# Two mixer blocks and a mixture of experts on one core: tensors laid out anew, and when the first expert weights are asked for

## The chip, the cores and the metric

The kernel runs on one core of one Trainium2 chip. The metric is the time of one execution on the device in microseconds; the median of the runs shown is compared. Engines are named as in the profile: PE (TensorE's matmuls), PEld (its weight loads, beside the matmuls), DVE (VectorE), ACT (ScalarE), POOL (GpSimd) and SP (SyncE, which here issues nearly all transfers).

## What is computed

256 tokens of 1024 features pass three parts, all in float32:

```python
x = first_block(x, ...)              # two hybrid layers (RG-LRU beside sparse attention)
h = rms_norm_2(x, norm_mix_w)        # second block
p = h @ w_in
y_mix = concat(rwkv7_mixer(p[..., :RW_COLS], ...), fox_mixer(p[..., RW_COLS:], ...))
x = x + y_mix @ w_out
h = rms_norm_2(x, norm_ffn_w)
x = x + hierarchical_moe(h, ...)     # 64 experts of width 512, two for each token
# each expert: hid = silu(xblk @ w_gate[e]) * (xblk @ w_up[e]);  y = hid @ w_down[e]
```

Every expert's three matrices are read, 2 MB each: 192 loads.

## The kernel before

The program has three parts. `layers_part` computes the first block, `mixer_part` the second block's mixers and its output projection, `experts_part` the router and the experts. The last two share one block of instructions: each engine runs through the mixer's and then the experts' instructions, in the order written out by hand, and waits for semaphores.

**Memory.** There are six weight slots of 16 KB per partition, and a work region that holds the mixer's tensors and whose first three rooms of slot size, and a lone room behind them (from column `EXTRA`), take expert weights once their tensors are dead. `expert_slots` (L2236 and around) gives three buffers each for gate, up and down: gate in slots 0 and 5 and region room 0, up in slots 1 and 2 and region room 1, down in slots 4 and 3 and region room 2. The lone room takes the first up weights; up 3 goes into slot 1 at once.

**The mixer's units.** After the projections (L1460, until about 411 us of the span) PE works through a fixed list of items, `ORDER`: turning tensors (L1631: TA, TV, TK, TB), products of the chunked recurrence on tiles of 32 and 64 rows and columns (L1663 to L1684), attention's part of the output for the second token tile (L1696), the writes (WRITES, two passes: L1784 and L1800), the gates GA (L1791), the state's chunk products (L1819 to L1823) and the reads of the state (L1832 to L1864). Then come the output projection (`out_fox` L1905, `out_rwkv` L1909), the router's logits (L1936), and the experts. SP asks for the first expert loads between them (`load_first_experts`, L2251), each behind a wait for the work that frees its room:

```python
sp.wait_ge(S["rkv_done"], 6)
load_first_experts(sp, a, mem, (("gate", 0),))
sp.wait_ge(S["chunk_made"], 1)
load_first_experts(sp, a, mem, (("up", 3),))
```

Then come up 0 behind `y_added` 3, down 0, gate 1 and gate 2 behind `y_made`, up 2 behind `y_transposed`, up 1 behind `out_done` 3 and down 1 behind `out_done` 4.

Down 2 follows as the first instruction of the experts' part on SP. So ten expert loads are asked for before expert 0 begins.

**The experts.** PE computes for expert e: gate (L2522, 32 matmuls of 128x128 in four column groups, each in two records), up (the same line), down of the expert before (L2535), the gates' turn, and the combination into PSUM (L2552). During the first four experts it also sorts the tokens (L2512). `rest_of_pass` on SP (L2344) asks for the rest in one order: gate 3 in two halves (L2347 behind half of gate 0, L2349 behind all of it), then gate e, up e, down e-1 (L2332, L2337, L2342), each behind the use that frees its buffer. SP works its list in order: a wait holds back all that stands behind it.

Of the kernel before, what the change touches and what calls it, by code (L numbers as in the profile page):

```python
# [23 lines left out]
P = 128  # L24
# [152 lines left out]
def layers_part(nc, ctx, a, mem, psum, const):  # L177
# [51 lines left out]
        yb_ready yb_transposed ybt_ready out_done x_added dve_step pool_step first_ss first_step first_rstd zeroed""".split()  # L229
# [39 lines left out]
    with nc.Block() as block:  # L269

        @block.sync
        def _(sp):
# [5 lines left out]
            def load_kw(l):  # L278
                kw = chunk(KW_S, NKW)
                sp.dma_start(kw[:, :, 0:256], win[l, :, COL_KW:COL_NG].rearrange("(p c) n -> p c n", c=KC))\  # L280
                    .then_inc(loaded[KW_S], 16)
                sp.dma_start(kw[:, :, 256:NKW], win[l, :, COL_BR:N_IN].rearrange("(p c) n -> p c n", c=KC))\
                    .then_inc(mem["br_loaded"], 16)

            def load_w1(l):
                for v, name in enumerate(("cmp_w1_k", "cmp_w1_v")):
                    sp.dma_start(w1_c[:, v], a[name][l].rearrange("(l p) h -> p l h", p=P)).then_inc(mem["w1_loaded"][v], 16)

            def load_small(l):

                sp.dma_start(gain[:, 0], shape(a["q_norm_g"][l:l + 1], P, HD)).then_inc(mem["small_in"], 16)
                sp.dma_start(gain[:, 1:3], shape(a["k_norm_g"][l:l + 1, 1:3], P, 2, HD)).then_inc(mem["small_in"], 16)
                sp.dma_start(gain_c, shape(a["k_norm_g"][l:l + 1, 0], P, HD)).then_inc(mem["small_in"], 16)
                for v, n in enumerate(("cmp_w2_k", "cmp_w2_v")):
                    sp.dma_start(w2[:, v], a[n][l]).then_inc(mem["small_in"], 16)
                for v, n in enumerate(("rg_wr", "rg_wi")):
                    for u in range(2):
                        r = slice(64 * u, 64 * u + 64)
                        sp.dma_start(wri[r, v, :, r], a[n][l].rearrange("(i u) c d -> u c i d", u=2)[u]).then_inc(mem["small_in"], 16)

            def load_tokens(m):
                sp.dma_start(X[:, m * D:(m + 1) * D], a["x"][0, m * P:(m + 1) * P]).then_inc(mem["x_in"][m], 16)

            load_tokens(0)
            sp.dma_start(mem["const"][:, :], a["constants"][:, 0:mem["const"].shape[1]]).then_inc(mem["const_in"], 16)
            load_tokens(1)
            sp.dma_start(norm_g, a["norm_g"].rearrange("l (p c) -> p l c", c=KC)).then_inc(mem["norm_in"], 16)
            w_query = win[0, :, COL_Q:COL_KC].rearrange("(p c) n -> p c n", c=KC)
            sp.dma_start(chunk(Q_S, 512)[:, 0:KC // 2], w_query[:, 0:KC // 2]).then_inc(mem["query_half_in"], 16)
            sp.dma_start(chunk(Q_S, 512)[:, KC // 2:], w_query[:, KC // 2:]).then_inc(loaded[Q_S], 16)  # L310
            for l in range(DEPTH):
                at = l * NROWS
                sp.dma_start(rows[at + ROW_CONV:at + ROW_CB], a["conv_w"][l].rearrange("k (i p) -> (k i) p", p=P)).then_inc(mem["rows_in"], 16)
                for r, n in ((ROW_CB, "conv_b"), (ROW_BR, "rg_br"), (ROW_BI, "rg_bi"), (ROW_LAM, "rg_lambda")):
                    sp.dma_start(rows[at + r:at + r + 4], a[n][l].rearrange("(i p) -> i p", p=P)).then_inc(mem["rows_in"], 16)
                for r, n in ((ROW_PEK, "cmp_pe_k"), (ROW_PEV, "cmp_pe_v")):
                    sp.dma_start(rows[at + r:at + r + LP], a[n][l].rearrange("(l t) d -> l (t d)", t=2)).then_inc(mem["rows_in"], 16)
# [36 lines left out]
        def _(pool):  # L354
# [6 lines left out]
            pool.wait_ge(mem["const_in"], 16)  # L361
# [25 lines left out]
        def _(act):  # L387
# [4 lines left out]
            for m in range(MT):  # L392
                act.wait_ge(mem["x_in"][m], 16)
# [133 lines left out]
        def _(pe):  # L527
            pe.wait_ge(mem["const_in"], 16)
# [10 lines left out]
            for l in range(DEPTH):  # L539
# [30 lines left out]
                if l == 0:  # L570
                    for c in range(KC):
                        if c % 4 == 0:
                            pe.wait_ge(S["ht_ready"], c // 4 + 1)
                            pe.wait_ge(mem["query_half_in"] if c == 0 else loaded[Q_S], 16)
# [5 lines left out]
                if l == 0:  # L580
                    query(1)
                    pe.wait_ge(mem["rows_in"], 16 * 7 * DEPTH)
# [15 lines left out]
                pe.wait_ge(mem["br_loaded"], weights)  # L598
# [17 lines left out]
                for i in range(CT):  # L616
                    if i == 2:
                        pe.wait_ge(S["z_ready"], was("z_ready") + 1)
                        pe.wait_ge(S["qk_copied"], was("qk_copied") + 12)
                        pe.wait_ge(mem["w1_loaded"][0], weights)  # L620
# [81 lines left out]
                pe.wait_ge(mem["w1_loaded"][1], weights)  # L702
# [7 lines left out]
                pe.wait_ge(mem["small_in"], weights * 9)  # L710
# [100 lines left out]
        def _(dve):  # L811
            dve.wait_ge(S["zeroed"], 5)
            for m in range(MT):
                dve.wait_ge(mem["x_in"][m], 16)
# [20 lines left out]
            dve.wait_ge(mem["norm_in"], 16)  # L835
            for m in range(MT):
                take_features(0, m)
            for l in range(DEPTH):
                was, lam, params = before(l), lam_both[:, :, l], params_both[:, l]
                dve.wait_ge(mem["small_in"], (l + 1) * 16 * 9)  # L840
# [235 lines left out]
def mixer_part(nc, ctx, block, a, mem, psum, layout, first, second):  # L1076
# [58 lines left out]
    state = view(qk_flat[:, 0:NCH * CT * HD], NCH, CT, HD)  # L1135
# [13 lines left out]
    def blocks(flat, i):  # L1149
# [24 lines left out]
        y_transposed yrt_ready out_done x_added dve_step pool_step""".split()  # L1174
# [39 lines left out]
    def _(sp):  # L1214
# [1624 lines left out]
```

## Time and profile before

| | |
|---|---|
| median of 3 runs | 1422.87 us (1422.43 to 1426.5) |
| profiled execution: span, first to last instruction | 1421.1 us |
| PE busy | 1071.9 us, 75% |
| DVE, ACT, POOL busy | 341.4, 218.0, 65.3 us |
| moved by DMA | 463.37 MB, mean 326 GB/s |
| chain that ended last | DMA 54%, PE 21%, rest of the shares under 2% each |

The profiled execution's time is known by its span; 1.8 us of the median lie around it. In a chain row the columns are start, duration and what it was; "issue" is time in which an engine waited for nothing that the profile shows. A window row gives its length, then the busy time of each engine with its count of instructions, the granted TensorE clock (1.00 is 2.4 GHz, 0.50 is 1.2 GHz), the busy share of the 16 DMA engines and GB/s. A row of the DMA queues gives packets, MB and share of the 16 engines; queue 1 carries SP's transfers, queue 8 instructions.

### The profile page before, as it was taken

To read this page: it belongs to the slowest core of one execution; us is meant where nothing else is said; L and a number is where in the kernel's file an instruction comes from. 1 tells how busy PE (TensorE), PEld (TensorE's weight loads), DVE (VectorE), ACT (ScalarE), POOL (GpSimd) and SP (SyncE) were. 2 spreads that over 40 slices of the span, in tenths; PEclk is the share of its full clock that TensorE was granted. 3 is DMA by queue.
4 is the path that set the end of the run, shared out by engine and by line. 5 is a ranking of instruction groups with operands and counts; after the bars stand their busy time and mean duration, and the time that the engine had idled before them with its cause. 6 is when DMAs were issued, how large, how long until landed. Compare 5 with 4: busy or idle time off the path is not lost.

```text
span 1421.1 us, 34626 instructions
## 1 busy us (share of the span) xinstructions
PE 1071.9 (75%) x15426; PEld 767.1 (54%) x15426; DVE 341.4 (24%) x971; ACT 218.0 (15%) x598; POOL 65.3 (5%) x115
## 2 busy tenths in 40 slices
PE   7999999999998999765656656665655665665665
PEld 4776577646886677644444444444444444544443
DVE  2563156312673451111101111110111101011111
ACT  1172117301432112000000000000000000000001
POOL 1100010001011100000000000000000000000000
PEclk9999999999999999988888888889888889889888
DMA  8852245133130799999999999999999999999997
GB/s 286 284 169 73 92 164 192 31 134 121 63 117 4 296 370 429 428 431 429 432 429 430 431 429 431 430 431 429 431 431 430 430 431 429 430 431 430 429 429 328
DMA packets 69328, 463.37 MB, mean 326 GB/s; under 512 B 14837, under 2 KB 18326, under 8 KB 44438
## 3 DMA queue, kind: packets, MB, share of 16 engines
q1 hardware_dynamic: 65088, 459.77, 78.5%
q10 hardware_dynamic: 4182, 2.74, 0.7%
q8 instruction: 46, 0.75, 0.2%
q14 instruction: 12, 0.10, 0.0%
HBM read 461.45 MB, written 1.05 MB: 325 GB/s over the span
## 4 chain that ended last, share of the span: by engine, by line
DMA 54%; PE 21%; issue 1%; DVE 1%; ACT 0%; POOL 0%; SPq 0%; POOLq 0%; DVEq 0%
DMA weight_slots<-in_exp_w_down_dram 54%; PE bank L2535 5%; PE bank L1460 3%; PE bank L2522 2%; PE bank L1475 1%; PE bank L2512 1%; PE bank L1455 1%; PE bank L1909 1%; PE bank L1696 1%; PE bank L2552 1%; PE bank L1677 0%; PE bank L1554 0%; PE bank L1684 0%; PE bank L2498 0%; PE bank L1631 0%
## 5 line engine op out<-in xcount | busy, mean ns | idle before, releaser
L2522 PE MATMUL bank<-weight_slots,work_region 128*32 128x128 f32 x5120 | 182.0, 302 | 114.6 <-DMA weight_slots<-in_exp_w_up_dram 94.5
L2522 PEld LDWEIGHTS bank<-weight_slots,work_region 128*32 128x32 f32 x5120 | 157.1, 121 | 141.2 <-DMA weight_slots<-in_exp_w_up_dram 104.7
L2535 PE MATMUL bank<-weight_slots,work_region 128*32 128x256 f32 x1376 | 118.1, 496 | 94.3 <-DMA weight_slots<-in_exp_w_down_dram 91.0
L2522 PE MATMUL bank<-work_region 128*32 128x128 f32 x2560 | 89.1, 298 | 60.0 <-DMA work_region<-in_exp_w_up_dram 51.3
L2535 PEld LDWEIGHTS bank<-weight_slots,work_region 128*32 128x32 f32 x1376 | 59.5, 135 | 137.5 <-issue 108.4
L2522 PEld LDWEIGHTS bank<-work_region 128*32 128x32 f32 x2560 | 76.6, 119 | 73.0 <-DMA work_region<-in_exp_w_up_dram 56.4
L2446 ACT COPY work_region<-bank 128x256 f32<-128x256 f32 x64 | 23.8, 373 | 597.3 <-PE bank L2535 597.3
L2708 DVE TENSOR_SCALAR work_region<-work_region 128x128 f32<-128x128 f32 x128 | 38.5, 343 | 287.2 <-PE bank L2543 287.2
L548 PE MATMUL bank<-weight_slots,normed_features 128*128 128x512 f32 (+2 forms) x272 | 92.7, 497 | 0.0
L2719 DVE TENSOR_TENSOR work_region<-work_region,bank 128x128 f32<-128x128 f32 x64 | 23.9, 373 | 278.3 <-PE bank L2522 278.3
L2535 PE MATMUL bank<-work_region 128*32 128x256 f32 x672 | 55.8, 484 | 44.4 <-DMA work_region<-in_exp_w_down_dram 43.7
L2552 PE MATMUL bank<-work_region 32*128 32x256 f32 x1024 | 80.9, 433 | 5.4 <-ACT work_region L2446 0.5
L2716 DVE SCALAR_TENSOR_TENSOR work_region<-work_region,bank 128x128 f32<-128x128 f32 x64 | 18.4, 288 | 221.9 <-ACT work_region L2432 221.9
L548 PEld LDWEIGHTS bank<-weight_slots,normed_features 128*128 128x128 f32 x272 | 51.2, 190 | 36.1 <-issue 31.6
L2552 PEld LDWEIGHTS bank<-work_region 32*128 32x128 f32 x1024 | 51.4, 208 | 25.6 <-ACT work_region L2446 22.6
L2535 PEld LDWEIGHTS bank<-work_region 128*32 128x32 f32 x672 | 28.8, 133 | 65.1 <-issue 46.4
L2396 POOL COPY work_region<-work_region 128x256 f32 x60 | 24.1, 402 | 815.7 <-PE bank L2522 775.9
L2432 ACT ACTIVATE work_region<-bank 128x128 f32<-128x128 f32 x64 | 17.8, 278 | 208.4 <-PE bank L2522 208.4
L1460 PE MATMUL bank<-normed_features,weight_slots 128*128 128x256 f32 x224 | 49.4, 380 | 0.0
L1460 PEld LDWEIGHTS bank<-normed_features,weight_slots 128*128 128x128 f32 x224 | 42.2, 190 | 5.6
L554 PE MATMUL bank<-normed_features,weight_slots 128*128 128x256 f32 x192 | 43.5, 381 | 0.0
L554 PEld LDWEIGHTS bank<-normed_features,weight_slots 128*128 128x128 f32 x192 | 35.9, 190 | 6.0 <-issue 0.8
(441 smaller groups left out, 1212.1 us busy)
## 6 DMA issues: line engine op xcount, KB each, us to landing
weight_slots<-in_exp_w_gate_dram SPq DMA_DIRECT2D x42, 2048.0 KB, 41.5
weight_slots<-in_exp_w_up_dram SPq DMA_DIRECT2D x42, 2048.0 KB, 40.8
weight_slots<-in_exp_w_down_dram SPq DMA_DIRECT2D x42, 2048.0 KB, 40.4
work_region<-in_exp_w_up_dram SPq DMA_DIRECT2D x22, 2048.0 KB, 41.0
work_region<-in_exp_w_gate_dram SPq DMA_DIRECT2D x21, 2048.0 KB, 41.5
work_region<-in_exp_w_down_dram SPq DMA_DIRECT2D x21, 2048.0 KB, 40.5
weight_slots<-in_w_in_dram SPq DMA_DIRECT2D x15, 2048.0 KB, 11.4
weight_slots<-in_w_out_dram SPq DMA_DIRECT2D x6, 2048.0 KB, 8.0
```

The source lines that it names most:

```text
L548: mm = nc.tensor.matmul(out, ht[:, c, m * P:(m + 1) * P], w[:, c, cols], start=c == 0, stop=c == KC - 1)
L554: mm = nc.tensor.matmul(out, w[:, c, cols], ht[:, c, :], start=c == 0, stop=c == KC - 1)
L1460: mm = nc.tensor.matmul(out, w[:, c, cols], ht[:, c, :], start=c == 0, stop=c == KC - 1)
L2396: nc.gpsimd.tensor_copy(xt[b], x_sorted[:, :, bass.ds(at, BLK)]).then_inc(Q["xt_ready"], 1)
L2432: nc.scalar.activation(th, B[4][:, 0:P], ACT.Tanh, scale=0.5).then_inc(Q["gate_tanh"], 1)
L2446: nc.scalar.copy(y, B[7][:, 0:256]).then_inc(Q["y_ready"], 1)
L2522: mm = nc.tensor.matmul(B[bank][BLK * j:BLK * (j + 1), 0:P], x[:, c], w[u][:, c, j * P:(j + 1) * P], start=c == 0, stop=c == KC - 1, tile_ ...
L2535: mm = nc.tensor.matmul(B[7][BLK * j:BLK * (j + 1), 0:256], hidt[u][:, BLK * k:BLK * (k + 1)], w_down[u][:, k, j * 256:(j + 1) * 256], sta ...
L2552: mm = nc.tensor.matmul(B[j][:, m * 256:(m + 1) * 256], sgt[u][r, m], y[r], start=False, stop=True, skip_group_check=True, tile_position=( ...
L2708: ins = V.tensor_scalar(sel_gate[:, m], const("slot_of"), p, g, ALU.is_equal, ALU.mult)
L2716: V.scalar_tensor_tensor(th, th, 1.0, B[4][:, 0:P], ALU.add, ALU.mult).then_inc(Q["hid_half"], 1)
L2719: V.tensor_tensor(by_row(hid), in_order(th), in_order(B[5][:, 0:P]), ALU.mult).then_inc(Q["hid_ready"], 1)
```

## The change

- In the mixer, tensors of the units get other places: `state` lies where `a_` was, the tokens' values `vtok` in the room of `lora_w` and in the tail of the raw projections, `wu` and `reads` in slot 5 behind `SLOT`.
- `w_out_2` is loaded by rows (attention's half, then the recurrence's half) instead of by columns; the first slot is free after attention's products.
- SP asks for up 0 after item TK1, down 0 after the first pass of the writes, gate 1 (now in the lone room) after GA1, gate 2 after the second chunk's decay is added, gate 4 (now in slot 5) after the y of both tiles is made, up 1 after attention's products, up 2 as before, and down 1 and down 2 after the last output product. Up 0 lies in slot 1.
- Four of the eight chunks of gate 3's weights go into dead rooms of the router's weights, the constants and the first token tile, in three pieces: after the logits, after the second tile is normed, after the tokens are seeded into PSUM. Two further pieces follow each quarter of gate 0, then up 3 in two halves behind half and all of up 0.
- Gate 4 is no longer loaded in the loop's first round. POOL's clearing of the sorted tokens' pad waits for gate 1 instead of up 0.
- Ten semaphores move from the whole program to the first part (not shown).

```diff
-    am, wu = room45(MT, NH, P), room45(MT, 2, NH, HD)
-    solve_in = room45(2, MT, NH, CHUNK)
+    am, solve_in = room45(MT, NH, P), room45(2, MT, NH, CHUNK)
+    inverse_t, spare = room45(MT, NH, CHUNK), room45(MT, NH, CHUNK)
+    assert room45.at[0] == SLOT
+    wu = room45(MT, 2, NH, HD)
     reads = room45(2, CT, T)
     a_, rx = reads[:, 0], reads[:, 1]
-    inverse_t, spare = room45(MT, NH, CHUNK), room45(MT, NH, CHUNK)
-    vtok = view(ps[:, 0:4].rearrange("p i t -> p (i t)"), MT, RW)
+    vtok = [lora_w, raw_flat[:, 12 * (T + 1):12 * (T + 1) + RW]]
...
-    state = view(qk_flat[:, 0:NCH * CT * HD], NCH, CT, HD)
+    state = view(a_.rearrange("p i t -> p (i t)"), NCH, CT, HD)
...
-        for h in range(2):
-            sp.wait_ge(S["rkv_done"], 2 * (h + 1))
-            dst = slot[:, WO2_S[h], :].rearrange("p (k n) -> p k n", k=KC)
-            sp.dma_start(dst, wout[0, :, h * 512:(h + 1) * 512].rearrange("(k p) n -> p k n", p=P)).then_inc(loaded[WO2_S[h]], 16)
+        for half, s in enumerate(WO2_S):
+            sp.wait_ge(S["rkv_done"], 2 * (half + 1))
+            dst = slot[:, s, :].rearrange("p (k n) -> p k n", k=CT)
+            rows_of = wout[0, (1 - half) * 512:(2 - half) * 512, :]
+            sp.dma_start(dst, rows_of.rearrange("(k p) n -> p k n", p=P)).then_inc(loaded[s], 16)
         sp.wait_ge(S["rkv_done"], 6)
         load_first_experts(sp, a, mem, (("gate", 0),))
-        sp.wait_ge(S["chunk_made"], 1)
-        load_first_experts(sp, a, mem, (("up", 3),))
-        sp.wait_ge(S["bonus_ready"], MT)
-        sp.wait_ge(S["y_added"], 3)
+        sp.wait_ge(S["item_made"], ORDER.index("TK1") + 1)
         load_first_experts(sp, a, mem, (("up", 0),))
+        sp.wait_ge(S["half_made"], 2 * MT)
+        load_first_experts(sp, a, mem, (("down", 0),))
+        sp.wait_ge(S["item_made"], ORDER.index("GA1") + 1)
+        load_first_experts(sp, a, mem, (("gate", 1),))
+        sp.wait_ge(S["g_taken"], 2)
+        load_first_experts(sp, a, mem, (("gate", 2),))
         sp.wait_ge(S["y_made"], MT)
-        load_first_experts(sp, a, mem, BEHIND_UNITS)
+        load_first_experts(sp, a, mem, (("gate", 4),))
+        sp.wait_ge(S["attention_out"], 1)
+        load_first_experts(sp, a, mem, (("up", 1),))
         sp.wait_ge(S["y_transposed"], MT)
         load_first_experts(sp, a, mem, (("up", 2),))
-        for i in range(2):
-            sp.wait_ge(S["out_done"], 3 + i)
-            load_first_experts(sp, a, mem, BEHIND_OUT[i:i + 1])
+        sp.wait_ge(S["out_done"], 4)
+        load_first_experts(sp, a, mem, (("down", 1), ("down", 2)))
...
+PARTS = ((2, 3), (3, 4), (0, 2))
+def gate3_rooms(mem):
+    return [view(mem["router"][:, 0:DE], 1, DE), view(mem["old_const"], 1, DE), view(mem["x"][:, 0:D], 2, DE)]
+def load_gate3_part(sp, a, mem, i):
+    first, last = PARTS[i]
+    src = a["exp_w_gate_2"][0, 3].rearrange("(p c) n -> p c n", c=KC)
+    sp.dma_start(gate3_rooms(mem)[i], src[:, first:last]).then_inc(mem["gate_parts_in"], 16)
...
         def rest_of_pass():
             src = into(3, "exp_w_gate_2").rearrange("a (p c) n -> p (a c) n", c=KC)
-            sp.wait_ge(Q["gate_half"], 1)
-            sp.dma_start(w_gate[0][:, 0:KC // 2], src[:, 0:KC // 2]).then_inc(mem["gate_half_in"], 16)
-            sp.wait_ge(Q["gate_done"], 1)
-            sp.dma_start(w_gate[0][:, KC // 2:], src[:, KC // 2:]).then_inc(gate_in[0], 16)
-            with sp.Fori(0, ROUNDS - 1) as k:
+            for i in range(2):
+                sp.wait_ge(Q["gate_part"], i + 1)
+                sp.dma_start(w_gate[0][:, 2 * i:2 * i + 2], src[:, 4 + 2 * i:6 + 2 * i]).then_inc(mem["gate_parts_in"], 16)
+            src = into(3, "exp_w_up_2").rearrange("a (p c) n -> p (a c) n", c=KC)
+            sp.wait_ge(Q["up_half"], 1)
+            sp.dma_start(w_up[0][:, 0:KC // 2], src[:, 0:KC // 2]).then_inc(mem["up_half_in"], 16)
+            sp.wait_ge(Q["up_done"], 1)
+            sp.dma_start(w_up[0][:, KC // 2:], src[:, KC // 2:]).then_inc(up_in[0], 16)
+            for e in range(4, 4 + NBUF):
+                if e > 4:
+                    load_gate(e, e - 2, e % NBUF)
+                load_up(e, e - 2, e % NBUF)
+                load_down(e - 1, e - 3, (e - 1) % NBUF)
+            with sp.Fori(1, ROUNDS - 1) as k:
...
-        load_first_experts(sp, a, mem, AT_EXPERTS)
+        sp.wait_ge(mem["logits_made"], 1)
+        load_gate3_part(sp, a, mem, 0)
+        sp.wait_ge(mem["xn_made"], MT)
+        load_gate3_part(sp, a, mem, 1)
+        sp.wait_ge(S["seeded"], 1)
+        load_gate3_part(sp, a, mem, 2)
         rest_of_pass()
...
         def one_pass():
-            pool.wait_ge(Q["up_done"], 1)
+            pool.wait_ge(Q["gate_done"], 2)
...
+        pe.wait_ge(loaded[WO2_S[1]], 16 * (DEPTH * 2 + 2))
         pe.wait_ge(S["yrt_ready"], 1)
```

## Rows read from the trace of the kernel before

**Rows 1.** The page, whole span in 40 slices: GB/s
```profile
GB/s 286 284 169 73 92 164 192 31 134 121 63 117 4 296 370 429 428 431 429 432 429 430 431 429 431 430 431 429 431 431 430 430 431 429 430 431 430 429 429 328
```

**Rows 2.** The chain that ended last, 592 to 676 us
```profile
592.10 40.34 DMA weight_slots<-in_exp_w_down_dram
...
636.00 40.35 DMA weight_slots<-in_exp_w_down_dram
```

**Rows 3.** Timeline of SP's queue: start, duration, issuing line, load
```profile
468.66 0.34 SPq L2251 DMA_DIRECT2D weight_slots<-in_exp_w_up_dram  x1
475.31 0.33 SPq L2251 DMA_DIRECT2D work_region<-in_exp_w_up_dram  x1
...
480.81 0.43 SPq L2251 DMA_DIRECT2D work_region<-in_exp_w_gate_dram  x1
...
502.76 0.36 SPq L2251 DMA_DIRECT2D work_region<-in_exp_w_down_dram  x1
519.77 0.33 SPq L2347 DMA_DIRECT2D weight_slots<-in_exp_w_gate_dram  x1
520.64 0.56 SPq L2349 DMA_DIRECT2D weight_slots<-in_exp_w_gate_dram  x1
...
536.72 0.33 SPq L2332 DMA_DIRECT2D work_region<-in_exp_w_gate_dram  x1
```

**Rows 4.** Windows ahead of expert 0, core 0
```profile
512.00:516.00 4.00, 2.44 (x20) 2.33 (x21) 2.90 (x14) 0.00 (x0) 0.00 (x0) 1.00 0.99 426
516.00:520.00 4.00, 4.00 (x77) 3.88 (x79) 3.72 (x13) 1.17 (x2) 0.23 (x1) 1.00 0.29 119
```

**Rows 5.** The chain that ended last, the units, 432 to 463 us
```profile
432.75 1.63 issue
...
436.86 1.72 PE bank L1696 x4
...
442.01 0.65 issue
...
446.34 3.78 PE bank L1696 x4
...
461.38 1.93 PE bank L1791 x8
```

**Rows 6.** A window from one of PE's stalls to the next
```profile
426.62:430.36 3.74, 2.45 (x127) 2.22 (x127) 1.50 (x4) 0.75 (x2) 0.00 (x0) 1.00 0.02 4
```

**Rows 7.** The page, DMA queues over the span: the instructions' queue
```profile
q8 instruction: 46, 0.75, 0.2%
```

**Rows 8.** DMA queues, 476.5 to 482.1 us
```profile
q1 hardware_dynamic: 127, 1.98, 92.1%
```

**Rows 9.** DMA queues, 482.1 to 483.1 us
```profile
q8 instruction: 1, 0.02, 5.9%
```

**Rows 10.** DMA queues, 440.2 to 441.5 us
```profile
q8 instruction: 1, 0.02, 5.3%
```

**Rows 11.** DMA queues, 465 to 470.2 us
```profile
q8 instruction: 2, 0.03, 2.3%
```

**Rows 12.** Timeline of DVE, 471 to 482 us
```profile
471.47 0.42 DVE L2138 TENSOR_TENSOR normed_tokens<-bank,work_region 128x256 f32<-128x256 f32 x1 [1.60 <-ACT normed_tokens L1435]
...
480.68 0.76 DVE L2164 TENSOR_REDUCE work_region<-bank 128x4 f32<-128x256 f32 x2
```

**Rows 13.** Timeline of PE's weight loads, 476 to 479 us
```profile
477.66 0.54 PEld L1841 LDWEIGHTS bank<-work_region,weight_slots 64*64 64x64 f32 x27 [1.18 <-issue]
```

**Rows 14.** Timeline of PE, 479 to 486 us
```profile
480.10 3.70 PE L1905 MATMUL bank<-weight_slots,work_region 128*128 128x512 f32 x8 [0.18 <-DVE work_region L2173]
484.02 0.66 PE L1900 MATMUL bank<-const_rows,work_region 128*128 128x128 f32 x4 [0.22 <-DVE work_region L2180]
```

**Rows 15.** Windows with the granted clock, core 0
```profile
441.88:445.30 3.42, 1.47 (x128) 1.25 (x128) 0.00 (x0) 1.33 (x3) 0.00 (x0) 1.00 0.02 5
...
476.00:479.40 3.40, 1.92 (x87) 1.65 (x81) 3.07 (x9) 0.00 (x0) 0.00 (x0) 1.00 0.90 284
```

More of the change, by code:

```diff
@@ L1395, in _ @@
         take(am[:, 1, :, 0:HD], "TA1", NH, HD)
-        whole(vtok[:, 0], "TV0")
-        whole(vtok[:, 1], "TV1")
+        whole(vtok[0], "TV0")
+        whole(vtok[1], "TV1")
         for m in range(MT):
@@ L1588, in _ @@
         weigh(5)
-        w_out = [slot[:, s, :].rearrange("p (k n) -> p k n", k=KC) for s in WO2_S]
+        w_attention, w_recurrent = [view(slot[:, s, :], CT, D) for s in WO2_S]
+        columns = [slice(h * 512, (h + 1) * 512) for h in range(2)]
         made = [0]
@@ L1693, in fox_half @@
                 pe.wait_ge(S["yft_ready"], m + 1)
-                pe.wait_ge(loaded[WO2_S[h]], 16 * (DEPTH * 2 + 2))
+                pe.wait_ge(loaded[WO2_S[0]], 16 * (DEPTH * 2 + 2))
             for k in ks:
-                mm = nc.tensor.matmul(out[:, :], yft[:, k, m * P:(m + 1) * P], w_out[h][:, 4 + k, :], start=k == 0, stop=k == 3)
+                mm = nc.tensor.matmul(out[:, :], yft[:, k, m * P:(m + 1) * P], w_attention[:, k, columns[h]], start=k == 0, stop=k == 3)
             return mm
@@ L1914, in _ @@
         turn_y(0)
-        out_fox(0, 1)
+        out_fox(0, 1).then_inc(S["attention_out"], 1)
+        pe.wait_ge(loaded[WO2_S[1]], 16 * (DEPTH * 2 + 2))
         pe.wait_ge(S["yrt_ready"], 1)
@@ L2382, in _ @@
                 load_first_experts(sp, a, mem, ALL_FIRST)
+                for i in range(len(PARTS)):
+                    load_gate3_part(sp, a, mem, i)
                 rest_of_pass()
@@ L2514, in gather_sorted, with into_hidden, chunks_of, gate3_chunks @@
                 mm.then_inc(Q["sorted_made"], 1)
-        def into_hidden(x, u, bank, w, done, halves=False):
-            for c in range(KC):
-                if halves and c % 4 == 0:
+        def into_hidden(x, bank, chunks, done, first_rows=False, parts=None, every=0):
+            for c, w in enumerate(chunks):
+                if first_rows and c % 4 == 0:
                     pe.wait_ge(Q["rows_taken"], c // 4 + 1)
                 for j in range(4):
-                    mm = nc.tensor.matmul(B[bank][BLK * j:BLK * (j + 1), 0:P], x[:, c], w[u][:, c, j * P:(j + 1) * P],
+                    mm = nc.tensor.matmul(B[bank][BLK * j:BLK * (j + 1), 0:P], x[:, c], w[:, j * P:(j + 1) * P],
                                           start=c == 0, stop=c == KC - 1, tile_position=(0, BLK * j))
-                if halves and c == KC // 2 - 1:
-                    mm.then_inc(Q["gate_half"], 1)
+                if parts and (c + 1) % every == 0 and c < KC // 2:
+                    mm.then_inc(parts, 1)
             mm.then_inc(done, 1)
+        def chunks_of(w):
+            return [w[:, c] for c in range(KC)]
+        def gate3_chunks():
+            rooms, chunks = gate3_rooms(mem), [None] * KC
+            for (first, last), weights in zip(PARTS, rooms):
+                for c in range(first, last):
+                    chunks[c] = weights[:, c - first]
+            for c in range(4, KC):
+                chunks[c] = w_gate[0][:, c - 4]
+            return chunks
         def down(e, u, use, last=False):
@@ L2560, in step @@
             x = first_xt[:, :, e * BLK:(e + 1) * BLK] if first else xt[b]
-            pe.wait_ge(gate_in[b], use * 16)
-            if first and e == 3:
-                pe.wait_ge(mem["gate_half_in"], 16)
+            if first and e == 1:
+                pe.wait_ge(mem["lone_in"], 16)
+            elif first and e == 3:
+                pe.wait_ge(mem["gate_parts_in"], 16 * (len(PARTS) + 2))
+            else:
+                pe.wait_ge(gate_in[b], use * 16)
             if tail:
@@ L2744, in rest_of_pass @@
             dve.sem_clear(pass_sems)
-            for weights in gate_in + up_in + down_in + [mem["lone_in"], mem["gate_half_in"]]:
+            for weights in gate_in + up_in + down_in + [mem["lone_in"], mem["gate_parts_in"], mem["up_half_in"]]:
                 dve.sem_clear(weights)
@@ L2793, in program @@
         }
-        for n in ("rows_in", "small_in", "br_loaded", "norm_in", "rows2_in", "router_in", "route_ready", "const_in", "query_half_in", "logits_made", "gate_half_in"):
+        mem["const"], mem["old_const"] = mem["all_const"][:, 0:first], mem["all_const"][:, P:P + DE]
+        assert layout["ident"] == (0, P) and first <= P + DE
+        for n in ("rows2_in", "router_in", "route_ready", "logits_made", "gate_parts_in", "up_half_in", "xn_made"):
             mem[n] = sem(n)
```

136 lines of the change are left out of this document (68 added, 68 removed).

## The prediction

> **What bounds the kernel now.** I read the page's slices first. From slice 16, some 550 us into the span, to the end DMA moves 428 to 432 GB/s without a break [rows 1]; ahead of that it is often idle, and from about 426 to 462 us it moves 4 GB/s. The chain that ended last says the same of the second half: it is the arrival of expert weights, one wait of 40 us behind the other, and from one to the next, nine loads further on, 43.90 us pass [rows 2]. A load of 2.10 MB thus takes 4.88 us, at 430 GB/s. So the time is set by two things: when this unbroken stream begins, and how many of the 192 loads have landed ahead of it. PE sets the first, as expert 0 cannot begin before the units and the router are done; rooms set the second.
>
> Then SP's queue [rows 3] and the windows ahead of expert 0 [rows 4]. SP has asked for ten loads by 502.76. They keep DMA full (0.99) until 516, and the next four microseconds are 0.29 busy. The eleventh load (gate 3) is asked for at 519.77 and 520.64. DMA thus stands empty some 3 to 4 us, for want of rooms, not of requests.
>
> Last the units themselves, where PE is the chain [rows 5]. What the reader is to see there is the word issue: 1.63 us at 432.75, 0.65 us at 442.01, where PE waits for no engine. Between the ends of two such stalls stand 127 matmuls and 127 weight loads [rows 6], with two waits 256 instructions. The page's queue 8 brought 46 packets with 0.75 MB [rows 7], 16 KB each, or 64 bytes for each of 256 instructions. So PE's program comes in blocks over the same DMA engines, and PE outruns it where tiles are small.
>
> **The change, part by part.** *Half a load ahead.* Three pieces of gate 3, 1.05 MB, go where DMA is empty. Down 1 and down 2 are asked for at 502.3 and 502.8 still; alone on DMA they land by about 514, and the pieces, 2.4 us, behind them. At 430 GB/s that is **-2.4 us**. The two later pieces begin after a quarter of gate 0 instead of half; half to whole is 0.87 us [rows 3], so a quarter is worth **-0.4 us**. Bounds: 0, if the stream is held up elsewhere, and -4, the whole empty stretch. Will DMA run dry after it? Gate 5 is asked for at 536.72 whatever happens; up to there SP asks for 3.5 loads instead of 4, 17.1 us. The flow starts at 521.2 (519.3, and the 1.9 us by which a load on its own, 6.8 us as shown below, is longer than 4.88), so it lasts until 538.3. That holds, by a little.
>
> *Five loads beside the units.* For DMA's account they are worth **nothing**: the last of the ten is asked for when it was, and all ten land before 517 in either kernel. Moved tensors, the order of w_out's rows, POOL's clearing of the pad and PE's one new wait I cost at nothing. PE's and DVE's order stays; the pad waits for one product of PE more, under cover of the sorting, which POOL must await anyway and which lasts until expert 3 (without that cover it would be those 2 us); the new wait is for weights asked for ahead of the units.
>
> *What these loads do to PE's program.* While up 0's data flows, 476.5 to 482.1, queue 1 has 92% of the engines and queue 8 nothing [rows 8]; a block comes as soon as it ends [rows 9], 6.8 us after that load was asked for (475.31). Six blocks in the trace begin so at the end of a load, none inside one of those loads. It waits for the load under way and not for all: gate 2 was already asked for at 480.81. From a packet's start to PE's next instruction 2.4 us pass: the packet of 440.2 [rows 10] ends the stall of 442.01 at 442.66 [rows 5]. Now each new load, put against the next block that PE needs:
>
> - Up 0 is asked for when TK1 is done, 436.9, and flows until 443.7. The block that came at 440.2 comes then, **+3.5 us**, as PE stands at 442.0 already; the blocks behind it move along.
> - Down 0 is asked for at 461.4 (end of the first pass of writes [rows 5]), and flows until 468.2. Of the two blocks that came in 465 to 470 [rows 11] the first, at 465.1, comes at 468.2 and is of use at 470.6. Counting 256 instructions at a time from the stall at 442.0, PE needs it at 468.4: **+2.2 us**. The next waits for gate 1's end (4.88 us on, 473.1), is of use at 475.5, and is needed at 473.3 + 2.2: nothing more. (Times from here on leave out the first 3.5, which moves requests and needs alike.)
> - Gate 2 is asked for when DVE's L2138 is done [rows 12], 471.9 + 2.2 = 474.1, and flows until 480.9. The seventh block from 442.0 on, for which PE stood 1.18 us before 477.66 [rows 13] behind up 3, comes at 480.9 and is of use at 483.3: 5.6 us later than before. Of that 2.2 are counted, and some 0.8 I take for slack (PE's next products wait for DVE before 480.68, and `out_fox`, 480.10 and 3.70 us, ends 0.2 us ahead of the turn at 484.02 [rows 12, 14]): **+2.6 us**.
>
> Bounds of the three together: 0, if blocks slip in between a load's packets, and 13, if the second waits for gate 1 as well. I take 8.3: rows 8 and 9 show this wait beside loads of the same size, and a block waiting for one of four. Everything up to expert 0 then stands 8.3 us later, and the stream with it.
>
> *The clock.* In 441.88 to 445.30 PE was busy 1.47 us, and the granted clock then was 0.50: four 128x512 matmuls took 3.78 us instead of 1.72 [rows 5, 15]. In 476.0 to 479.4, with 1.92 us, it stayed 1.00. The third stall, 4.3 us without work, is nearer to the first, and behind it come `out_fox`'s eight matmuls, 3.70 us [rows 14]. Between 0 (none falls into the low level) and 2.4 (five or six do) I take **+1.2 us**. The low level at 445 I leave as it was, as PE stalls there in both.
>
> **Sum:** -2.4 - 0.4 + 8.3 + 1.2 = +6.7 us. The profiled execution's span of 1421.1 becomes 1427.8; the median of the runs, 1.8 above that span, becomes **1429.6**. A measurement here can tell about 0.3%, 4.3 us, from no change.
>
> **Rivals.** *Blocks come in time*: the loads hide, as they are meant to, and only the half load ahead counts: 1422.9 - 2.8 = 1420.1, not slower. For it: the stall beside up 3's load was only 1.18 us [rows 13]. Against it: rows 8 and 9, and that the units need a block every 3.7 us [rows 6]. It decides if the packet due at 440.2 starts before 442. The Trainium skill ("Runtime: NRT & Kernel Launch", Instruction fetch mechanics) says that crossing a 16 KiB block is one tail-bump, "mostly hidden"; by that rule the time would be 1420.1. The trace agrees on the block, 16 KB, but not that it hides: PE stood 1.63 us at 432.75 with an idle DMA. I give this 0.15.
>
> *Only the first stall lasts*: PE reaches the later blocks with slack that I do not see, or down 0's and gate 2's wait falls on DVE's chain: +3.5 to +6 - 2.8, so about 1424 to 1426. For it: DVE is the chain from 476 us on. Against it: the chain runs over PE at each of the three places [rows 5, 13]. 0.22.
>
> *More than that*: the pieces buy nothing because the stream has a gap around 536 anyway, and the low clock takes in most of `out_fox`: 8.3 + 2.4 = +10.7, 1433.6. 0.08.
>
> **How the numbers follow.** The forecast has 0.55. Its own range is 1426 to 1432 (stalls 5 to 9.4 us, clock 0 to 2.4, with -2.8). The range from 1419.5 to 1433.5 takes in the first rival nearly whole and half of the last. Slower by over 0.3%: 0.50 of the forecast, 0.04 of the second rival, 0.08 of the third, 0.62. Within: 0.05 + 0.18 + 0.10 = 0.33. Faster by more: only if the first rival holds and the empty stretch is filled whole, 0.05.
>
> **What would show it.** Queue 8: a block some 3.5 us later than 440.2, at the end of up 0. The chain: issue of some 4 us from 442.0, 2 us near 472, 4 us near 482. SP's request behind half of gate 0, 519.77 now, near 529. The window of the same width ahead of expert 0 shows one megabyte more landed, and the stream afterwards no gap at 537. If the blocks stand where they stood, or the stalls are there and that request comes at 520 all the same, the prediction is wrong; if the stream is broken behind expert 0, the first term is.

## The result, and the profile after

The changed kernel takes 1434.99 us (median of 4 runs, 1433.22 to 1435.51), the kernel before on the same occasion 1424.68 us (4 runs, 1422.43 to 1428.66). The ratio is 1.0073, 95% interval 1.006 to 1.0087: slower by some 10 us. The profiled span is 1431.2 us, against 1421.1.

**Where the loss lies.** The chain that ended last, in the units, answers to [rows 5]:

```profile
442.12 3.39 issue
...
447.87 1.35 issue
449.22 3.54 PE bank L1704 x4
...
459.85 4.82 PE bank L1792 x124
...
471.92 0.83 issue
...
477.77 1.01 issue
...
482.13 2.95 issue
...
487.41 4.90 PE bank L1913 x8
...
526.81 3.67 PE bank L2560 x128
```

The reader is to see that the 0.65 us of issue at 442.01 has become 3.39, that issue of 0.83, 1.01 and 2.95 us stands near 472, 478 and 482, and that two groups of the same matmuls take longer: the 124 of the writes' first pass (L1792; L1784 before) 4.82 us in place of 3.42, and the first eight of `out_fox` (L1913) 4.90 on the chain. PE's timeline gives those eight 4.97 us, in place of 3.70 [rows 14]. The last row is expert 0's gate. Before, it begins at 518.70, so the start is **8.1 us later**. From there to the end of the span pass 904.4 us, before 902.4: **2.0 us more**, although half a load more has landed ahead. The forecast had 2.8 us less there.

SP's queue (start, duration, issuing line, load), answering to [rows 3]:

```profile
437.00 0.34 SPq L2262 DMA_DIRECT2D weight_slots<-in_exp_w_up_dram  x1
464.74 0.33 SPq L2262 DMA_DIRECT2D weight_slots<-in_exp_w_down_dram  x1
466.63 9.81 SPq L2262 DMA_DIRECT2D work_region<-in_exp_w_gate_dram  x2
...
510.76 0.43 SPq L2262 DMA_DIRECT2D work_region<-in_exp_w_down_dram  x1
516.01 0.33 SPq L2278 DMA_DIRECT2D router_weights<-in_exp_w_gate_dram  x1
...
519.51 0.33 SPq L2278 DMA_DIRECT2D tokens<-in_exp_w_gate_dram  x1
527.44 1.83 SPq L2369 DMA_DIRECT2D weight_slots<-in_exp_w_gate_dram  x2
```

Up 0 is asked for at 437.00, down 0 at 464.74, and the row of 466.63 holds two requests, gate 1 and, some 9 us later, gate 2. The DMA queues beside up 0, 437 to 443.1 us and 443.1 to 444.5 us (packets, MB, share of the 16 engines), answering to [rows 8, 9]:

```profile
q1 hardware_dynamic: 113, 1.85, 84.7%
```

```profile
q8 instruction: 1, 0.02, 4.3%
```

The block of PE's program that came at 440.2 before [rows 10] now comes behind most of the load (1.85 of 2.10 MB), 6.2 us after up 0 was asked for, and PE stands until 445.51.

The granted clock, in windows as in [rows 15]:

```profile
459.21:462.62 3.41, 3.41 (x88) 3.13 (x84) 0.69 (x1) 0.71 (x2) 3.25 (x4) 0.50 0.02 5
486.52:489.93 3.41, 3.41 (x22) 1.87 (x18) 2.31 (x6) 0.00 (x0) 1.45 (x1) 0.50 0.52 125
```

Neither stands in the first profile of the kernel before: PE is busy throughout, at 1.2 GHz. The second lies behind the stall of 2.95 us and takes in the first half of `out_fox`'s first eight matmuls; the first is the reason for the 4.82 us of the writes. Whether they belong to the change is for the repeats to say.

**The stream.** DMA over 600 to 1400 us, before and after:

```profile
DMA packets 23628, 344.11 MB, mean 430 GB/s; under 512 B 2626, under 2 KB 2626, under 8 KB 2626
```

```profile
DMA packets 23532, 342.75 MB, mean 428 GB/s; under 512 B 2613, under 2 KB 2613, under 8 KB 2613
```

In the same 800 us, without a break in either, the changed kernel moves 1.36 MB less, 0.4%. Forty microseconds behind expert 0's start 367.3 MB are left in the kernel before, some 854 us at 430.1 GB/s; 0.4% of that is **+3.4 us**. The forecast had no such term.

**The half load.** DMA up to expert 0's gate and in the 50 us behind it, before and after:

```profile
DMA packets 42528, 80.38 MB, mean 155 GB/s; under 512 B 11860, under 2 KB 15349, under 8 KB 41205
...
DMA packets 1510, 20.01 MB, mean 400 GB/s; under 512 B 161, under 2 KB 161, under 8 KB 161
```

```profile
DMA packets 41937, 81.43 MB, mean 155 GB/s; under 512 B 11909, under 2 KB 15398, under 8 KB 40614
...
DMA packets 1694, 19.63 MB, mean 393 GB/s; under 512 B 176, under 2 KB 176, under 8 KB 432
```

The 1.05 MB are there, as forecast. But 0.38 MB are lost again within 50 us, 0.27 of them in the first 8: there gate 3's later pieces and up 3's halves are asked for one by one, and from 530 to 532 the 16 engines are 0.64 and 0.74 busy. That the pieces cause this loss is argued from the order of the requests; no run tried it. 0.67 MB are left, 1.6 us.

### The profile page after: what moved, and what is told of

It reads as the page before. It is cut to its first block, busy times and chain, and to the rows that moved or that the text cites. A ratio compares the mean times of both kernels' runs of the same rounds, so it can differ in the third digit from the quotient of the medians.

```text
span 1431.2 us, 34632 instructions
## 1 busy us (share of the span) xinstructions
PE 1073.2 (75%) x15426; PEld 769.7 (54%) x15426; DVE 341.6 (24%) x971; ACT 217.9 (15%) x598; POOL 65.3 (5%) x115
## 3 DMA queue, kind: packets, MB, share of 16 engines
HBM read 461.45 MB, written 1.05 MB: 323 GB/s over the span
## 4 chain that ended last, share of the span: by engine, by line
DMA 54%; PE 21%; issue 2%; DVE 1%; ACT 0%; SPq 0%; POOL 0%; POOLq 0%; DVEq 0%
DMA weight_slots<-in_exp_w_down_dram 54%; PE bank L2585 4%; PE bank L1467 3%; PE bank L2560 2%; PE bank L1482 1%; PE bank L2550 1%; PE bank L1462 1%; PE bank L1918 1%; PE bank L1704 1%; PE bank L2602 1%; PE bank L1913 1%; PE bank L1685 0%; PE bank L1561 0%; PE bank L1792 0%; PE bank L1692 0%
## 5 line engine op out<-in xcount | busy, mean ns | idle before, releaser
L2560 PE MATMUL bank<-weight_slots,work_region 128*32 128x128 f32 x5120 | 185.7, 306 | 120.4 <-DMA weight_slots<-in_exp_w_up_dram 98.6
L2585 PE MATMUL bank<-weight_slots,work_region 128*32 128x256 f32 x1376 | 114.7, 484 | 90.3 <-DMA weight_slots<-in_exp_w_down_dram 86.3
```

What stands on the lines that cost most here:

```text
L2560: mm = nc.tensor.matmul(B[bank][BLK * j:BLK * (j + 1), 0:P], x[:, c], w[:, j * P:(j + 1) * P], start=c == 0, stop=c == KC - 1, tile_positi ...
L2585: mm = nc.tensor.matmul(B[7][BLK * j:BLK * (j + 1), 0:256], hidt[u][:, BLK * k:BLK * (k + 1)], w_down[u][:, k, j * 256:(j + 1) * 256], sta ...
```

## The experiments

Theory: PE's program comes in blocks over the same DMA engines, and each early load holds up the block that is due beside it. Rival: the moved tensors and the order of `w_out_2`'s rows slow the units. Open was whether the slower stream belongs to the kernel or to the execution. The stretch from the first stall (442.12 in the changed kernel, 442.01 before) to expert 0's gate leaves out what differs ahead of it from one execution to the next, so it is compared beside the times.

**The two kernels again.** No edit.

> The kernel before, unchanged, on the same chip as the others of this call. Two readings of the slower stream (600 to 1400 us of the span: 430.1 GB/s before, 428.4 after, some 3.4 us) are told apart here. If the rate belongs to the kernel: about 430.1 GB/s here and about 428.4 in the repeat of the changed kernel. If it belongs to the execution: the two kernels of this call lie within 0.5 GB/s of each other, or the order turns round. Expert 0's gate begins at 518.7 +- 0.5 us either way.

> The changed kernel once more. Blocks wait for loads: the same stalls as in the first profile (block beside up 0 near 443.1, beside down 0 near 470.4, beside gate 2 near 482.7), expert 0's gate at 526.8 +- 0.7, time 10 us over the kernel before (8 us of the start, some 3.4 of the stream's rate if that is the kernel's, less 1.5 of the half load). If the rate belongs to the execution: 6 to 8 us over the kernel before, and the rate within 0.5 GB/s of its repeat.

Measured: 1424.08 us (12 runs; the kernel before, run beside it, 1424.82, ratio 0.9998, 0.9986 to 1.001), and 1436.33 (1.0081, 1.0064 to 1.0098). From 600 to 1400 us 344.1 MB and 342.7 MB once more: **the rate belongs to the kernel**. The absolute start does scatter: expert 0's gate at 523.54 and 531.16, not at 518.7 and 526.8 as expected. Of those 4.8 and 4.4 us, 3.1 and 2.3 lie ahead of the units' stall, and the rest goes with a low stretch of the clock near 516 and near 527 us that the first profiles have not.

The writes' first pass in the kernel before, in the first profile and in the repeat:

```profile
457.97 3.42 PE bank L1784 x124
```

```profile
458.45 4.91 PE bank L1784 x124
```

The kernel before, too, can run these matmuls at 1.2 GHz. They take 4.82 and 4.97 us in the two profiles of the changed kernel, 3.42 in others that have the same stalls (all pieces asked for at once, region moved back; both below), and 4.78 in one more without an early load (the kernel before with all rooms moved). So this fall **is not shown to belong to the change**.

**All of the change but the early requests.**

```diff
         sp.wait_ge(S["item_made"], ORDER.index("TK1") + 1)
-        load_first_experts(sp, a, mem, (("up", 0),))
         sp.wait_ge(S["half_made"], 2 * MT)
-        load_first_experts(sp, a, mem, (("down", 0),))
         sp.wait_ge(S["item_made"], ORDER.index("GA1") + 1)
-        load_first_experts(sp, a, mem, (("gate", 1),))
+        sp.wait_ge(S["chunk_made"], 1)
+        load_first_experts(sp, a, mem, (("up", 0),))
+        sp.wait_ge(S["bonus_ready"], MT)
+        sp.wait_ge(S["y_added"], 3)
+        load_first_experts(sp, a, mem, (("down", 0),))
         sp.wait_ge(S["g_taken"], 2)
-        load_first_experts(sp, a, mem, (("gate", 2),))
         sp.wait_ge(S["y_made"], MT)
-        load_first_experts(sp, a, mem, (("gate", 4),))
+        load_first_experts(sp, a, mem, (("gate", 1),))
+        load_first_experts(sp, a, mem, (("gate", 2),))
+        load_first_experts(sp, a, mem, (("gate", 4),))
```

> All of the change but the early requests: up 0, down 0 and then gate 1, gate 2, gate 4 are asked for behind the same work as the kernel before asks for up 3, up 0, and down 0, gate 1, gate 2. Blocks wait for loads: blocks come where they came before (440.2, 465.1, 475.5), expert 0's gate begins at 518.7 +- 1, and the time is 1.5 us under the kernel before if the slower stream belongs to the execution, 2 us over it if it belongs to the kernel. Rival, the moved tensors, the order of w_out's rows or PE's new wait cost the time: expert 0's gate at 524 to 527 all the same, and 7 to 10 us over the kernel before.

Measured: 1427.62 us, 2.8 over the kernel before (1.0022, 1.001 to 1.0034). Its chain of waits:

```profile
444.27 0.65 issue
...
459.19 3.42 PE bank L1795 x124
...
519.96 3.67 PE bank L2563 x128
```

`out_fox`'s first eight matmuls on PE's timeline, with all requests late and in the changed kernel:

```profile
481.33 3.70 PE L1916 MATMUL bank<-weight_slots,work_region 128*128 128x512 f32 x8 [0.17 <-DVE work_region L2186]
```

```profile
487.34 4.97 PE L1913 MATMUL bank<-weight_slots,work_region 128*128 128x512 f32 x8
```

The added stalls are gone, and so are both falls of the clock. The rival falls: with all tensors moved the units take what they took, 75.69 us from the first stall to expert 0's gate against 76.69. The early requests cost the 8 us; the slower stream stays (342.7 MB from 600 to 1400 us).

**Early loads one by one.** First only the request behind TK1, then the later three places without it. Late again means behind the chunk product, behind `y_added` 3 and behind `y_made`. Without the first request each load takes the place of the next one.

```diff
         load_first_experts(sp, a, mem, (("up", 0),))
         sp.wait_ge(S["half_made"], 2 * MT)
+        sp.wait_ge(S["item_made"], ORDER.index("GA1") + 1)
+        sp.wait_ge(S["chunk_made"], 1)
         load_first_experts(sp, a, mem, (("down", 0),))
-        sp.wait_ge(S["item_made"], ORDER.index("GA1") + 1)
+        sp.wait_ge(S["bonus_ready"], MT)
+        sp.wait_ge(S["y_added"], 3)
         load_first_experts(sp, a, mem, (("gate", 1),))
         sp.wait_ge(S["g_taken"], 2)
+        sp.wait_ge(S["y_made"], MT)
         load_first_experts(sp, a, mem, (("gate", 2),))
-        sp.wait_ge(S["y_made"], MT)
```

```diff
         sp.wait_ge(S["item_made"], ORDER.index("TK1") + 1)
-        load_first_experts(sp, a, mem, (("up", 0),))
         sp.wait_ge(S["half_made"], 2 * MT)
-        load_first_experts(sp, a, mem, (("down", 0),))
+        load_first_experts(sp, a, mem, (("up", 0),))
         sp.wait_ge(S["item_made"], ORDER.index("GA1") + 1)
-        load_first_experts(sp, a, mem, (("gate", 1),))
+        load_first_experts(sp, a, mem, (("down", 0),))
         sp.wait_ge(S["g_taken"], 2)
-        load_first_experts(sp, a, mem, (("gate", 2),))
+        load_first_experts(sp, a, mem, (("gate", 1),))
         sp.wait_ge(S["y_made"], MT)
+        load_first_experts(sp, a, mem, (("gate", 2),))
         load_first_experts(sp, a, mem, (("gate", 4),))
```

> The changed kernel with one early request left, that behind TK1 (up 0); down 0, gate 1 and then gate 2, gate 4 are asked for as in the kernel with all of them late (1427.6). If each early load holds up the block that is due beside it: one block, the one due near 440, comes at that load's end (issue + 6 us), 3.5 us over the kernel with all late, 1431. Rival, the stalls run into one another and the first decides: 1435 to 1436. Rival, the first is made up later: 1427.6.

> The changed kernel without the request behind TK1: up 0, down 0 and gate 1 take the three later early places (after the first pass of the writes, after GA1, after the second chunk's decay), gate 2 and gate 4 come behind y. If each early load holds up its block: those two stalls alone (2.2 and 2.6 us) and the low clock of up to 1.2, so 4.8 to 6 us over the kernel with all late, 1432.4 to 1433.6. Rival, the first decides: 1427.6. Rival, each of the two loads at the second place holds up a block: 1436 and more.

Measured: 1428.76 us (1.0039, 1.0027 to 1.0052) and 1430.49 (1.0046, 1.0029 to 1.0064), each beside 1424.18 for the kernel before. Over the kernel with all late that is 1.1 and 2.9 us by the medians, 1.8 and 3.5 by what each lies over the kernel before on its own occasion (4.6, 6.3 and 2.8): less than expected. The chains, of the first and of the second:

```profile
441.95 3.39 issue
...
520.92 3.67 PE bank L2563 x128
```

```profile
442.06 0.65 issue
...
467.36 0.83 issue
...
473.21 1.28 issue
...
477.85 2.67 issue
...
483.45 4.09 PE bank L1913 x8
...
523.64 3.67 PE bank L2560 x128
```

| kernel | from the stall to expert 0's gate, us | over all late | from there to the end of the span |
|---|---|---|---|
| before | 76.69 | | 902.4 |
| all late | 75.69 | | 906.7 |
| only TK1 | 78.97 | 3.3 | 904.7 |
| without TK1 | 81.58 | 5.9 | 904.5 |
| the change | 84.69 | 9.0 | 904.4 |

Up to expert 0 the two parts add up to the whole, 3.3 + 5.9 = 9.2 against 9.0, and each is near what was expected. Each figure is of one profile, though: six of kernels without an early load spread from 75.3 to 78.4 us, and the repeat of the changed kernel has 86.8. So a part is known to some 2 us, and so close a fit is luck.

The times add up less well: 1.8 and 3.5 us against 8.7 for the whole (1436.33 over 1427.62). Some 2 us come back behind expert 0's start in each of the three kernels, as gate 3's pieces have landed by then (81.42 to 81.43 MB moved); with all late they have not (80.88 MB). The parts hold this gain twice and the whole once; the other 1.4 us are unexplained.

**Pieces.** First, four loads in four pieces each, all asked for at once:

```diff
+        pieces = 4 if (name, e) in split else 1
+        n = dst.shape[1] // pieces
+        for i in range(pieces):
+            done = mem["early_in"] if i < pieces - 1 else ready
+            sp.dma_start(dst[:, i * n:(i + 1) * n], src[:, i * n:(i + 1) * n]).then_inc(done, 16)
...
+                pe.wait_ge(mem["early_in"], 16 * 12)
```

> The changed kernel with up 0, down 0, gate 1 and gate 2 each asked for in four pieces of 0.52 MB in place of one load, at the same places. If a block of PE's program waits for the end of the request under way: it waits for a piece, some 1.3 us, the three blocks come near 441, 466 and 477, expert 0's gate begins at 520 to 522, and the time falls by 5 to 7 us against the changed kernel. Rival, what stands in the queue holds a block up, however it is cut: blocks near 443, 470 and 483 as before, no gain. Rival, pieces cost more to issue and to move: a later start than 526.8.

Then, with only the request behind TK1, each piece asked for when the last has landed:

```diff
+        for i in range(4):
+            if i:
+                sp.wait_ge(mem["early_in"], 16 * i)
+            sp.dma_start(dst[:, 2 * i:2 * i + 2], src[:, 2 * i:2 * i + 2]).then_inc(mem["early_in"] if i < 3 else ready, 16)
```

> As the kernel with the one early request (up 0 behind TK1), but that load goes in four pieces of 0.52 MB, each asked for when the one ahead has landed, so that never more than one piece stands in the queue. If a block waits for what was queued ahead of it: it waits for one piece at most, the stall near 444 stays near 0.7 to 1.5 us, and the time is that of the kernel with all late, 1427.6 to 1429. Rival, any transfer beside the units holds the blocks up by the time that 2.1 MB take in all, or several times by a piece: 1431 and more.

Measured: all at once 1435.60 us (1.0078, 1.0061 to 1.0094), no gain. Its DMA queues from 439.7, when up 0 was asked for, to 445.8, and from there to 447:

```profile
q1 hardware_dynamic: 468, 1.73, 82.5%
```

```profile
q8 instruction: 1, 0.02, 5.0%
```

The block did come ahead of the load's end, but only when 1.73 of 2.10 MB had passed, more than three of the four pieces. The Trainium skill (DMA: Bandwidth & Descriptors, Queues, rings and completion order) says that an engine takes turns between queues and drains a packet, typically some 9 to 17 descriptors, before it switches. If each packet that the rows count is one descriptor, a whole load has 8 of 16 KB for each engine; that a block comes near a load's end agrees with this. The split load goes in packets of 4 KB, 8 for each engine in a piece, and some 26 had passed when the block came; that is beyond the typical figure. How far ahead an engine takes in what is queued was not tried.

Spaced, with one piece in the queue at a time: 1426.11 us (1.0015, 1.0003 to 1.0028), 2.65 less than the same kernel with up 0 in one load. SP's queue and the stall:

```profile
439.33 11.15 SPq L2271 DMA_DIRECT2D weight_slots<-in_exp_w_up_dram  x4
```

```profile
444.46 0.65 issue
...
520.95 3.67 PE bank L2569 x128
```

The load is asked for as early as before, 2.1 MB move beside the units, and the stall is what it is without them. So it isn't the bytes moved beside the units; it is how much stands queued ahead of a block. (Waiting for each piece also spreads the load over some 11 us.) The stretch to expert 0's gate is 76.49 us, and by then 81.43 MB have moved: it is the early load, and not the delay, that makes room for gate 3's pieces.

**The kernel before, with one load early.**

```diff
-        sp.wait_ge(S["chunk_made"], 1)
+        sp.wait_ge(S["item_made"], ORDER.index("TK1") + 1)
         load_first_experts(sp, a, mem, (("up", 3),))
```

> The kernel before with one edit: up 3 is asked for behind item TK1 in place of the first chunk product (468.66). If a load beside the units holds up PE's block: the block due near 440 comes at the load's end, 3.5 us; of that up to 1.2 come back, as the block that stood behind up 3 (1.18 us at 477.66) comes free: 1427 to 1428.3. Rival, blocks come in time: 1424.7. Rival, moved tensors matter beside the loads, and without them nothing happens: 1424.7 as well, with the block near 440 late in the trace.

Measured: 1427.38 us, 3.2 over the median of the kernel before (ratio of the runs 1.0017, 1.0007 to 1.0027). Its chain:

```profile
444.35 3.39 issue
...
523.66 3.68 PE bank L2522 x128
```

The same 3.39 us, and 79.31 us from there to expert 0's gate in place of 76.69, in a kernel in which no tensor has moved.

**The address.** The changed kernel reads gate 3 out of the constants' room, for which that tensor was widened:

```diff
-            "const": sbuf("const_rows", first),
+            "all_const": sbuf("const_rows", P + DE)[:, :],
             "region": sbuf("work_region", REGION)[:, :],
```

`first` is 604, P + DE is 640. The work region behind it, rooms of one third of all loads, thus begins at byte 141952 of a partition in place of 141824. The old address is a multiple of 512 (277 x 512), the new one lies 128 bytes beyond it, as the weight slots do in both kernels (16512, counted back by the sizes of the tensors between). Four kernels try the address. In the changed kernel two small tensors, moved ahead of the region, put it back at a multiple of 512:

```diff
+            "router_index": ctx.enter_context(nc.sbuf_tensor("router_index", [P, 2 * MT * 8], U32)),
+            "expert_start": ctx.enter_context(nc.sbuf_tensor("expert_start", [1, NE], I32)),
             "region": sbuf("work_region", REGION)[:, :],
```

In the kernel before, wider constants move it as the change does:

```diff
-            "const": sbuf("const_rows", first),
+            "const": sbuf("const_rows", 640)[:, 0:first],
```

Two more, the kernel with all requests late and the kernel before, have constants of 640 columns and the two small tensors ahead of the slots, so that slots and region both begin at multiples of 512:

```diff
+            "router_index": ctx.enter_context(nc.sbuf_tensor("router_index", [P, 2 * MT * 8], U32)),
+            "expert_start": ctx.enter_context(nc.sbuf_tensor("expert_start", [1, NE], I32)),
             "slots": sbuf("weight_slots", NSLOT * SLOT)[:, :].rearrange("p (s n) -> p s n", s=NSLOT),
```

> The changed kernel with two small tensors (router_index, expert_start) put ahead of the work region, so that the region begins at a byte address that is a multiple of 512 again, as in the kernel before (141824 there, 141952 in the changed kernel, whose constants take 640 columns in place of 604). If that address sets the rate of the loads into the region: from 600 to 1400 us 430.1 GB/s in place of 428.4, and 3 to 3.5 us less than the changed kernel, 1432 to 1433; expert 0's gate stays late. Rival, the slower stream comes from the order of the loads or the rooms of the gates: 428.4 and no gain.

> The kernel before with 640 columns for the constants, which moves the region from byte 141824 to 141952 and changes nothing else. If the region's address sets the rate: 428.4 GB/s from 600 to 1400 us in place of 430.1, and the time 3 to 3.5 us longer, 1427.5 to 1428.5. Rival, the address does not matter: 430.1 and the time of the kernel before.

> All of the change but the early requests, with the two small tensors ahead of the weight slots, so that slots and region both begin at multiples of 512. If the address sets the rate of a load: a load into any of the nine rooms takes 4.84 us (that of the region's in the kernel before) in place of 4.895, 433 to 434 GB/s, some 9 us less over the 165 loads behind expert 0 than the same kernel without it (1427.6): 1418 to 1420. Rival, only the region gains, or it was not the address: 1424 (430.1 GB/s), or 1427.6.

> The kernel before with its slots at a multiple of 512 too (its region is at one already). If the address sets the rate: 433 to 434 GB/s and 5.5 to 6.5 us less than the kernel before, 1418 to 1419.5. Rival, slots gain nothing: 430.1 GB/s and 1424.8.

DMA over 600 to 1400 us, in this order:

```profile
DMA packets 23630, 344.16 MB, mean 430 GB/s; under 512 B 2625, under 2 KB 2625, under 8 KB 2625
```

```profile
DMA packets 23535, 342.76 MB, mean 428 GB/s; under 512 B 2615, under 2 KB 2615, under 8 KB 2615
```

```profile
DMA packets 23684, 344.93 MB, mean 431 GB/s; under 512 B 2630, under 2 KB 2630, under 8 KB 2630
```

```profile
DMA packets 23692, 345.01 MB, mean 431 GB/s; under 512 B 2635, under 2 KB 2635, under 8 KB 2635
```

| kernel | median us | ratio to before (1424.71) | start to end of the span |
|---|---|---|---|
| changed, region at a multiple of 512 | 1430.89 | 1.0049 (1.0031 to 1.0067) | 902.3 |
| before, region moved by 128 bytes | 1428.41 | 1.0032 (1.0019 to 1.0044) | 906.0 |
| all late, all rooms at multiples of 512 | 1421.80 | 0.9982 (0.997 to 0.9995) | 899.9 |
| before, all rooms at multiples of 512 | 1421.96 | 0.9976 (0.9965 to 0.9988) | 899.7 |

128 bytes are worth what the stream lost, in either kernel and in either direction. With all nine rooms at such addresses it gains again, to 431.2 GB/s; less than the 433 to 434 expected, probably because the 4.84 us for a load into the region was read from landings whose neighbours share the gain. A load takes 4.90 us with none of the rooms so placed, 4.88 with a third and 4.86 with all (800 us by the MB moved). Two kernels come out ahead of both given ones, by 2.8 us; the gain is the address's. Among these two, the rest of the change without its early requests is worth nothing.

## Why the prediction was wrong

It gave 1429.6 us, at most 1433.5; the changed kernel takes 1434.99.

- **The step that failed: "Moved tensors ... I cost at nothing."** One tensor that no step names, the constants', grew by 36 columns, and all that lies behind it moved. This costs 3.4 us in the stream. With the address put back, the same kernel lies 6.2 us over the kernel before; the forecast was 6.7. That this comes so near is in part luck, as two other steps missed in opposite directions: expert 0 starts 8.1 us later (7.6 in the repeat) where 8.3 + 1.2 were forecast, and the half load brings less than 2.8.
- **Half a load ahead, -2.4 and -0.4, was too large.** The bytes are there. Of 1.05 MB 0.67 are left after 50 us, and to the end of the span kernels with the same address gain 0.9 to 1.6 us (904.4, and 905.1 in the repeat, against 906.0) or 0.1 to 0.4 (902.3 against 902.4 and 902.7). The step asked whether DMA would run dry ahead of gate 5's request. It did not: that request comes at 545.14, and from 543 to 545 the engines are full, at 434 GB/s. The loss is in the first 8 us behind expert 0's start, which the step did not price.
- **"For DMA's account they are worth nothing" was off too.** With all five requests late only 0.50 of the 1.05 MB are ahead of expert 0 (80.88 MB against 80.38); with up 0 alone early, whole or in spaced pieces, all of it is, and the rest of the span is 2 us shorter (904.7 against 906.7).
- **PE's program, +8.3, held, at some 7.5.** Three early loads, three places, each beside a block: 3.39 us of issue in place of 0.65, then 0.83 and 1.01 (not 2.2), then 2.95. Taken away, put into the kernel before, and cut in time, the load moves the stall with it. The rivals in which blocks come in time, or only the first stall lasts, are out: only TK1 costs some 3.3 us up to expert 0 and the other places 5.9, the clock included.
- **The clock, +1.2, held at `out_fox`.** Its first eight matmuls take 3.70 us in all nine profiles without the early loads at the later places, and more in all five with them: 4.97 in the changed kernel, 4.61 in its repeat, 3.8 to 4.2 in the other three. In those the fall begins earlier and takes in more of the 32 matmuls ahead of them (L1856). From the start of these to the end of the eight pass 5.7 to 6.4 us in the five, 5.0 with all late: 0.7 to 1.4 us. The 1.4 us at the writes come and go in either kernel.
- The last rival gave 1433.6 and came nearest in number, by pieces that buy nothing and a clock that takes in most of `out_fox`. Both are partly so. The 3.4 us that it lacks and the change has are neither.

Open is whether the pieces' lead is really worth less where the region is at its old address, as repeats of one kernel differ by up to 0.7 us there, and why low stretches of the clock come at the writes and just ahead of expert 0 in some executions and not in others.

## What to carry to other kernels

Before a load is put beside work that runs through many small instructions, look for the blocks of that engine's program in the DMA queues; here a load that stood whole in the queue held such a block up, and asking for it in pieces helped only when each piece waited for the one before. When a tensor changes size, list the addresses of all that lies behind it, and compare the bytes moved in a stretch where DMA is never idle: 0.4% there is as large as many an edit. Price the start of the stream behind a transfer that fills an empty stretch, too: here over a third of its bytes were lost again within 50 us.

## What was not expected of the hardware

- The address of a room within the partition sets the rate of loads into it: at multiples of 512 bytes a load of 2.10 MB takes 4.86 us, at 128 bytes beyond 4.90. No other offset was tried.
- A block of PE's program passed ahead of the last of four queued pieces, not of the second: 1.73 of 2.10 MB went first.
- The granted clock fell to 1.2 GHz for 3.41 us behind the added stall ahead of `out_fox`, in all five profiles that have that stall, at 0.7 to 1.4 us. The other fall of the first profile, at the writes, stands in the repeat of the kernel before as well (4.91 us against 3.42).
